# One inference step of a hybrid streaming encoder: the shifted copy of the bias table is made in four parts, early in the third stage

## Chip, cores and metric

The kernel runs on all 8 cores of one Trainium2 chip. Each core works on its own stream and its own two decode sequences, with the same weights and the same program, and no core talks to another. The metric is the device time of the slowest core, in microseconds.

## What is computed

One layer of an encoder, for a prompt of 4096 rows and 32 sample rows per core, width 1024:

```python
def layer_forward(x, mixer, norm_g, f1_g, f1_u, f1_d, w_in, ln_g, ln_b,
                  w_ba, w_bg, w_o, f2_g, f2_u, f2_d):
    x = x + 0.5 * rms_norm(swiglu(rms_norm(x, norm_g[0]), f1_g, f1_u, f1_d), norm_g[1])
    h = rms_norm(x, norm_g[2])
    q, k, v, u, gv, ga, gb = jnp.split(h @ w_in, SPLIT_POINTS, axis=-1)
    u = jax.nn.gelu(u, approximate=False)
    vn = layer_norm(jax.nn.gelu(gv, approximate=False), ln_g, ln_b)
    attn, gm, state = mixer(q, k, v, u, vn)
    merged = jax.nn.sigmoid(ga) * (attn @ w_ba) + jax.nn.sigmoid(gb) * (gm @ w_bg)
    x = x + rms_norm(merged @ w_o, norm_g[3])
    x = x + 0.5 * rms_norm(swiglu(rms_norm(x, norm_g[4]), f2_g, f2_u, f2_d), norm_g[5])
    return x, state
```

The attention in the mixer looks back over a window of 128 positions and adds a relative-position bias, one number per head and distance:

```python
def relative_bias(table, q_pos, k_pos):
    rel = k_pos[None, :] - q_pos[:, None]
    b = table[t5_bucket(rel)].astype(jnp.float32)
...
    s = jnp.einsum('...qhgd,...khd->...hgqk', q, k).astype(jnp.float32) * (HEAD_DIM ** -0.5) + bias
```

The feed-forward width is 2816 and there are 16 heads. Matmuls run in bf16, sums in f32.

## The kernel before

**Stages.** The prompt is cut into eight tiles of 512 rows. The kernel goes through a fixed list of stages, numbered k from 0. Stages 0, 1 and 2 run the first feed-forward on a pair of tiles each. Stage 3 (`LONE`) runs it on tile 6 and the sample rows. Then mixer stages (the first is stage 4, `FIRST_M`) alternate with feed-forward stages. `CONST` is `FIRST_M - 2`, stage 2, so it is the third stage.

**Pieces and the ring.** All weights are cut into pieces of 512 KB in bf16. A feed-forward stage has 33 of them (`PER`): pieces 0 to 21 are gate and up columns in turn, 22 to 32 the down product. They pass through a ring of six slots in SBUF. Stages from 1 on load them from the DRAM tensor `wsc` (line 1976): when TensorE is done with piece i, SyncE loads the piece six places later into the slot that came free. For a pair of tiles a piece is 32 matmuls of 128x512; in stage 3 it is half of that and the sample rows.

**Who fills `wsc`.** Stage 0 casts the first feed-forward's weights straight into the ring and writes them back to `wsc`. All others are cast from f32 by DMAs that GpSimd issues (line 1808, `convert`), two or three at each second gate group in stages 1 and 2, with at most eight of them under way.

**SyncE's order.** SyncE issues all other DMAs, in one order written out by hand: `ffn(k)` walks the pieces of a stage, and for each piece does the ring load first (it waits until TensorE has finished the piece), then whatever belongs to that place: stores of the previous stage's rows to `x1d` (line 1948) from piece 2 on, input loads (line 1934), transposes (line 1956), and last `bias_tables(k, i)`.

**The bias.** A small product in stage 0 leaves a table of 16 heads by 384 distances, which SyncE writes to the DRAM tensor `tsc` (line 1981). The mixer needs it with row p shifted by p. This shifted copy, `skew`, 128 x 16 x 256 in f32 (2 MB), is made by one DMA from DRAM to DRAM: for every head and every p it copies 256 numbers (1 KB) that start at 127 - p in the head's row. Its pattern has the 16 heads outermost. It is issued at piece 27 of the third stage. `skew` is read at the end of stage 3, into the tile `bias` (line 2012) and in eight small reads into `biasS` (line 1990), for the mixer stages behind it. The semaphore `skewed` guards both.

Of the kernel before, what the change touches and what calls it, by code (L numbers as in the profile page):

```python
# [37 lines left out]
class Marks:  # L38
# [6 lines left out]
    def up(self, name, *key, by=1):  # L45
        self.count[name] = self.count.get(name, 0) + by
        self.value[(name,) + key] = self.count[name]
        return by
# [91 lines left out]
CONST = FIRST_M - 2  # L140
# [125 lines left out]
def build_program(known=None):  # L266
# [37 lines left out]
    tsc = nc.dram_tensor("tsc", [16, 384], F32, kind="Internal").ap()  # L304
    skew = nc.dram_tensor("skew", [128, 16, 256], F32, kind="Internal").ap()
# [3 lines left out]
    with ExitStack() as es:  # L309
# [1610 lines left out]
        def sync_program(e):  # L1920
# [57 lines left out]
            def bias_tables(k, i):  # L1978
                if (k, i) == (0, 2):
                    w.wait_ge("tst")  # L1980
                    e.dma_start(out=tsc, in_=tst).then_inc(S["tsc"], up("tsc", by=16))
                elif (k, i) == (CONST, 27):
                    w.wait_ge("tsc")
                    e.dma_start(out=skew.rearrange("p h c -> h p c"),
                                in_=bass.AP(tensor=tsc.tensor, offset=127, ap=[[384, 16], [-1, 128], [1, 256]])).then_inc(
                        S["skewed"], up("skewed", by=16))
                elif (k, i) == (LONE, 31):
                    w.wait_ge("skewed")
                    for c in range(8):
                        e.dma_start(out=biasS[16 * c:16 * c + 16, :, :],  # L1990
                                    in_=bass.AP(tensor=skew.tensor, offset=c * 256,
                                                ap=[[4096, 16], [8 * 256, 2], [1, 144]])).then_inc(S["bsl"], up("bsl", by=16))
                elif (k, i) == (CONST, 6):
                    for two in range(2):
                        e.dma_start(out=tab[:].rearrange("p (g two) i -> p g two i", two=2)[:, :, two, :],
                                    in_=bsd.to_broadcast([128, 512]).rearrange("p (g i) -> p g i", g=4)).then_inc(
                            S["bsbl"], up("bsbl", by=16))
                elif (k, i) == (CONST, 14):
                    w.wait_ge("setup", "ws")
                    e.dma_start_transpose(out=wsT[:, :, :], in_=wsb.rearrange("p g j -> p (g j)")).then_inc(  # L2000
                        S["wst"], up("wst", "w", by=16))
                    e.dma_start_transpose(out=kTc[:, :, :], in_=ckb.rearrange("p s f -> p (s f)")).then_inc(
                        S["wst"], up("wst", "all", by=16))
                elif (k, i) == (CONST, 26):
                    w.wait_ge("wst", "all")
                    for s in range(2):
                        e.dma_start(out=wsTs[32 * s:32 * s + 16, :, :], in_=wsT[0:16, :, 0:16]).then_inc(
                            S["wstc"], up("wstc", by=16))
                elif (k, i) == (LONE, 29):
                    normed(FIRST_M)  # L2010
                    w.wait_ge("skewed")
                    e.dma_start(out=bias, in_=skew).then_inc(S["bias"], up("bias", by=16))
# [16 lines left out]
            def normed(k):  # L2029

                i, tt = subtiles(k)[-1]
                w.wait_ge("hb", k, 0, 3)
                w.wait_ge("hb", k, i, tt)
# [38 lines left out]
            def ffn(k):  # L2072
# [4 lines left out]
                for i in range(22 if st.star else 0, PER):  # L2077
# [47 lines left out]
                    if i == 28 and k < FIRST_M and k != LONE:  # L2125
                        normed(k + 1)
                        x_load(k, 0, "res")
                        if k < 2:
                            x_load(k, 1, "res")
                    bias_tables(k, i)  # L2130

            def mixer(k):
# [170 lines left out]
```

## Time and profile before

| | us |
|---|---|
| median of 3 runs | 2960.17 |
| lowest and highest run | 2956.49, 3055.26 |
| profiled execution: time | 2953.18 |
| profiled execution: span of the slowest core (core 3) | 2951.7 |
| spans of the eight cores | 2937.5 to 2951.7 |

The span goes from the first to the last instruction on a core. The time of an execution is that of the slowest core with what lies around it, here 1.5 us more. The rows further down come from this one profiled execution, on core 3 where no other core is named, in microseconds from the start of the span.

### The profile page before, as it was taken

What the parts mean: (1) busy time and instruction counts of PE and PEld (TensorE: products, weight loads), DVE (VectorE), ACT (ScalarE), POOL (GpSimd) and SP (SyncE); (2) the same over time, 40 slices, a digit from 0 to 9 for tenths busy, and PEclk for the clock granted to TensorE, in tenths of its full rate; (3) what the DMA queues carried; (4) which work ended last, traced back from release to release, by engine and by line L of the source; (5) the groups of instructions that cost most, each with busy time, mean ns of one, the idle gap of its engine ahead of it and who ended that gap; (6) DMA issues with size and microseconds to landing.
All of it is one profiled execution on the core that took longest, in us unless ns stands there. A gap on an engine that the chain in (4) does not pass through costs nothing.

```text
span 2951.7 us, 48662 instructions; the slowest of 8 cores (2937.5 to 2951.7 us)
## 1 busy us (share of the span) xinstructions
PE 2889.9 (98%) x16060; PEld 1353.4 (46%) x16060; DVE 1372.4 (46%) x2469; ACT 972.5 (33%) x2518; POOL 290.4 (10%) x407
## 2 busy tenths in 40 slices
PE   6999999999999999999999999999999999999997
PEld 3444444444544444444444444444444444444453
DVE  3213222222344644663654564465466365456432
ACT  2202212111225325514513523542551451353221
POOL 1110120110001011010010110101101001020100
PEclk9999999999999999999999999999999999999999
DMA  9998999999788988999789779778887977857662
GB/s 208 220 168 202 229 154 205 196 195 197 256 247 205 233 243 251 233 259 267 184 217 276 186 185 277 218 187 245 248 193 222 276 185 217 242 155 185 214 204 99
DMA packets 515029, 633.31 MB, mean 215 GB/s; under 512 B 305296, under 2 KB 390912, under 8 KB 514656
## 3 DMA queue, kind: packets, MB, share of 16 engines
q1 hardware_dynamic: 413264, 578.01, 71.5%
q0 software_dynamic: 101520, 52.17, 16.0%
q8 instruction: 136, 2.23, 0.3%
q14 instruction: 109, 0.89, 0.1%
HBM read 548.23 MB, written 104.78 MB: 221 GB/s over the span
## 4 chain that ended last, share of the span: by engine, by line
PE 89%; DMA 5%; SPq 3%; ACT 2%; issue 1%; DVE 1%; DVEq 0%; POOL 0%; ACTq 0%; POOLq 0%
PE ps L650 55%; PE ps L753 18%; PE ps L1096 4%; PE ps L1054 4%; PE ps L935 4%; DMA ring<-wsc 2%; SPq L1956 2%; PE ps L850 1%; PE ps L828 1%; ACT area L1225 1%; DMA x<-xp 1%; PE ps L699 1%; PE ps L902 0%; DMA hT<-post 0%; SPq L1976 0%
## 5 line engine op out<-in xcount | busy, mean ns | idle before, releaser
L650 PE MATMUL ps<-hT,ring 128*128 128x512 bf16 x7264 | 1616.0, 379 | 12.4 <-DMA ring<-wsc 8.1
L650 PEld LDWEIGHTS ps<-hT,ring 128*128 128x128 bf16 x7264 | 695.1, 98 | 824.2 <-issue 20.8
L753 PE MATMUL ps<-ring,area 128*128 128x512 bf16 x2816 | 613.6, 380 | 5.2 <-DVE post L1431 3.4
L753 PEld LDWEIGHTS ps<-ring,area 128*128 128x128 bf16 x2816 | 274.3, 98 | 339.0 <-issue 12.0
L1168 ACT ACTIVATE junk<-ps 128x512 bf16<-128x512 f32 (+1 forms) x198 | 116.4, 595 | 804.7 <-PE ps L753 479.2
L1485 DVE TENSOR_TENSOR area<-ps,sgt 128x512 bf16<-128x512 f32 x220 | 125.4, 589 | 405.3 <-PE ps L650 363.8
L1225 ACT ACTIVATE area<-sgt,nm 128x256 bf16<-128x256 f32 (+1 forms) x512 | 251.1, 493 | 90.0 <-DVE nm L1595 80.5
L1177 ACT ACTIVATE sgt<-ps 128x512 f32<-128x512 f32 x220 | 108.4, 515 | 434.4 <-PE ps L650 413.5
L1431 DVE TENSOR_TENSOR post<-ps,gpoF 128x512 f32<-128x512 f32 x104 | 68.2, 686 | 381.8 <-ACT junk L1168 342.0
L1716 DVE SCALAR_TENSOR_TENSOR post<-post,ps 128x512 f32<-128x512 f32 x176 | 119.8, 685 | 196.5 <-ACT post L1325 196.3
L650 PE MATMUL ps<-area,ring 128*128 128x512 bf16 x864 | 195.5, 379 | 0.0
L1586 DVE TENSOR_TENSOR sgt<-ps,x 128x1024 f32<-128x1024 f32 (+1 forms) x128 | 150.6, 1200 | 77.8 <-PE ps L828 77.8
L1325 ACT ACTIVATE post<-ps 128x512 f32<-128x512 f32 x176 | 103.3, 591 | 242.3 <-PE ps L650 242.2
L1595 DVE TENSOR_REDUCE nm<-sgt 128x4 f32<-128x1028 f32 (+1 forms) x128 | 151.2, 1197 | 0.0
L1725 DVE SCALAR_TENSOR_TENSOR area<-post,ps 128x512 bf16<-128x512 f32 x176 | 117.5, 681 | 34.3 <-PE ps L650 33.2
L1452 DVE SCALAR_TENSOR_TENSOR x<-post,rpost,x 128x1024 f32<-128x1024 f32 x80 | 98.4, 1280 | 69.1 <-DMA x<-x2d 54.9
L1149 ACT ACTIVATE junk<-x 128x1024 bf16<-128x1024 f32 x96 | 101.0, 1052 | 86.2 <-DVE x L1452 46.8
L650 PEld LDWEIGHTS ps<-area,ring 128*128 128x128 bf16 x864 | 83.5, 98 | 99.7 <-issue 0.7
L1843 POOL TENSOR_TENSOR dsk<-nm,sink 128x8 f32<-128x8 f32 x64 | 12.7, 199 | 1124.3 <-DVE nm L1595 1124.3
L1096 PE MATMUL ps<-ring,area 128*128 128x512 bf16 x512 | 112.3, 379 | 0.0
L935 PE MATMUL ps<-ring,hT 128*128 128x512 bf16 x512 | 112.3, 379 | 0.0
L1054 PE MATMUL ps<-area,ring 128*128 128x512 bf16 x512 | 112.3, 379 | 0.0
(185 smaller groups left out, 1873.0 us busy)
## 6 DMA issues: line engine op xcount, KB each, us to landing
ring<-wsc SPq DMA_DIRECT2D x660, 512.0 KB, 5.0
x<-x1d SPq DMA_DIRECT2D x16, 2048.0 KB, 11.6
x<-xp SPq DMA_DIRECT2D x13, 2048.0 KB, 16.5
wsc<-ring SPq DMA_DIRECT2D x33, 512.0 KB, 8.4
x2d<-x SPq DMA_DIRECT2D x32, 512.0 KB, 6.4
yp<-x SPq DMA_DIRECT2D x32, 512.0 KB, 5.4
x1d<-x SPq DMA_DIRECT2D x28, 512.0 KB, 11.7
x<-x2d SPq DMA_DIRECT2D x7, 2048.0 KB, 12.9
```

Of the source, the lines that this page charges most:

```text
L650: ins = e.matmul(out=out, lhsT=ring[:, slot, kc * 256 + lc * 128:kc * 256 + (lc + 1) * 128], rhs=rhs_of(kc), start=(kc == 0), stop=(kc == 7))
L753: ins = e.matmul(out=down_bank(k, i, half, tt), lhsT=act[:, fc, tt * 128:tt * 128 + 128], rhs=ring[:, sd, at + n * 512:at + (n + 1) * 512] ...
L935: ins = e.matmul(out=out, lhsT=hT[:, kc, tt * 128:(tt + 1) * 128], rhs=ring[:, slot, kcl * 512:(kcl + 1) * 512], start=(kc == 0), stop=(kc ...
L1054: ins = e.matmul(out=bank(k, 1, c % 4), lhsT=ring[:, slot, kc * 256 + (c % 2) * 128:kc * 256 + (c % 2 + 1) * 128], rhs=AT[:, kc, :], start ...
L1096: ins = e.matmul(out=down_bank(k, i, half, tt), lhsT=mTsp[:, kc * 64:kc * 64 + 128] if i else mT[:, kc, tt * 128:tt * 128 + 128], rhs=ring ...
L1168: e.activation(out=out[:P, 0:n], in_=down_bank(k, i, half, tt)[:P, 0:n], func=AF.Square, accum_out=pss[:P, half, c:c + 1]).then_inc(S["sqo ...
L1225: ins = e.activation(out=Pb[:, g % 2, h4 * 256 + lo:(h4 + 1) * 256], in_=negS[:, g % 2, h4, lo:256], func=AF.Exp, scale=-1.0, bias=nm[:, u ...
L1485: e.tensor_tensor(out=out, in0=up_at, in1=sg, op=ALU.mult).then_inc(S["act"], up("act", k, i, fc))
L1586: e.tensor_tensor(out=negS[:, g % 2, :, lo:256].rearrange("p (c h) x -> p c h x", c=2), in0=pair.rearrange("p (h c x) -> p c h x", c=2, h= ...
L1595: e.tensor_reduce(out=nm[:, u, 4 * p:4 * p + 4], in_=negS[:, g % 2, :, lo:257], axis=mybir.AxisListType.X, op=ALU.min).then_inc(S["ttr"], ...
L1716: e.scalar_tensor_tensor(out=t2b[:, i % 4, :], in0=t2b[:, i % 4, :], scalar=1.0, in1=rot_bank(k, (kind, i)), op0=ALU.add, op1=ALU.mult).th ...
L1725: e.scalar_tensor_tensor(out=actx[:, i, :], in0=t2b[:, i % 4, :], scalar=0.5, in1=rot_bank(k, (kind, i)), op0=ALU.mult, op1=ALU.mult).then ...
```

## The change

In the third stage, `bias_tables` no longer issues one DMA at piece 27. It issues a quarter of the copy, four heads, at each of the pieces 0, 1, 2 and 3, behind whatever else belongs to that piece. Each quarter raises `skewed` by 16, and the readers wait for the sum of the four. The bytes moved, their packets and their readers stay as they were.

```diff
@@ -1979,10 +1979,10 @@
                 if (k, i) == (0, 2):
                     w.wait_ge("tst")
                     e.dma_start(out=tsc, in_=tst).then_inc(S["tsc"], up("tsc", by=16))
-                elif (k, i) == (CONST, 27):
+                elif k == CONST and i < 4:
                     w.wait_ge("tsc")
-                    e.dma_start(out=skew.rearrange("p h c -> h p c"),
-                                in_=bass.AP(tensor=tsc.tensor, offset=127, ap=[[384, 16], [-1, 128], [1, 256]])).then_inc(
+                    e.dma_start(out=skew[:, 4 * i:4 * i + 4, :].rearrange("p h c -> h p c"),
+                                in_=bass.AP(tensor=tsc.tensor, offset=127 + 4 * i * 384, ap=[[384, 4], [-1, 128], [1, 256]])).then_inc(
                         S["skewed"], up("skewed", by=16))
                 elif (k, i) == (LONE, 31):
                     w.wait_ge("skewed")
```

## Rows read from the trace of the kernel before

**Rows 1.** The page's first part: engines, busy us, share of the span, instructions.

```profile
PE 2889.9 (98%) x16060; PEld 1353.4 (46%) x16060; DVE 1372.4 (46%) x2469; ACT 972.5 (33%) x2518; POOL 290.4 (10%) x407
```

**Rows 2.** The chain of waits, 440 to 900 us: start, duration, what.

```profile
494.75 151.95 PE ps L650 x704
...
695.20 9.29 SPq L1976
...
707.06 26.98 DMA ring<-wsc
```

**Rows 3.** Timeline of TensorE, 718 to 745 us: start, duration, idle time before.

```profile
727.90 1.89 PE L650 MATMUL ps<-hT,ring 128*128 128x512 bf16 x8 [1.31 <-DMA ring<-wsc]
...
734.28 3.38 PE L650 MATMUL ps<-hT,ring 128*128 128x512 bf16 x8 [2.38 <-DMA ring<-wsc]
```

**Rows 4.** Busy time by stretch: engines, then granted clock (PEclk), DMA share, GB/s.

```profile
734.00:736.00 2.00, 1.72 (x5) 0.69 (x6) 2.00 (x4) 0.00 (x0) 0.00 (x0) 0.63 0.68 264
736.00:738.00 2.00, 2.00 (x13) 0.80 (x12) 0.05 (x1) 0.18 (x1) 0.00 (x0) 0.52 0.19 78
```

**Rows 5.** TensorE's waits, 640 to 900 us, core 0 and then core 4.

```profile
PE ps L650 <- DMA ring<-wsc: 1.7, 1, 1.7
...
PE ps L650 <- DMA ring<-wsc: 2.7, 1, 2.7
```

**Rows 6.** The view of all cores: span and mean granted clock.

```profile
core 4: 2948.1 us, clock 0.998
```

**Rows 7.** Timeline of SyncE's queue, 686 to 742 us.

```profile
688.72 0.56 SPq L1984 DMA_DIRECT2D skew<-tsc  x1
```

**Rows 8.** DMA issues between 688 and 705 us: count, size, us to landing.

```profile
skew<-tsc SPq DMA_DIRECT2D x1, 2048.0 KB, 37.7
ring<-wsc SPq DMA_DIRECT2D x1, 512.0 KB, 9.5
...
x<-xp SPq DMA_DIRECT2D x1, 2048.0 KB, 28.2
ring<-wsc SPq DMA_DIRECT2D x1, 512.0 KB, 32.6
```

**Rows 9.** The table's write to DRAM: duration in ns, start in us.

```profile
L1981 SPq DMA_DIRECT2D tsc<-tab x1: 677/677/677, 35.1 to 35.1; - x1
```

**Rows 10.** Busy time by stretch, columns as in rows 4.

```profile
530.00:540.00 10.00, 10.00 (x48) 4.58 (x47) 5.06 (x6) 0.83 (x3) 1.43 (x2) 1.00 1.03 139
...
700.00:710.00 10.00, 10.00 (x48) 4.53 (x47) 0.00 (x0) 0.00 (x0) 0.00 (x0) 1.00 0.99 130
```

**Rows 11.** DMA queues in 700:710, 560:570, 520:530 (SyncE q1, GpSimd q0): packets, MB, share.

```profile
q1 hardware_dynamic: 878, 0.90, 64.3%
q0 software_dynamic: 792, 0.40, 34.3%
...
q0 software_dynamic: 761, 0.59, 54.9%
q1 hardware_dynamic: 771, 0.71, 26.7%
...
q1 hardware_dynamic: 572, 2.08, 69.4%
```

**Rows 12.** Timeline of GpSimd, 440 to 760 us.

```profile
510.91 2.65 POOL L1808 DMA_DIRECT2D wsc<-wba  x4 [11.58 <-PE ps L650]
...
552.35 0.84 POOL L1808 DMA_DIRECT2D wsc<-f2g  x1 [12.38 <-PE ps L650]
```

**Rows 13.** DMA issues near 543.2, 544.7, 553.7 and 557.0 us, as rows 8.

```profile
ring<-wsc SPq DMA_DIRECT2D x1, 512.0 KB, 11.3
...
tab<-bsd SPq DMA_DIRECT2D x2, 256.0 KB, 22.2
...
x<-xp SPq DMA_DIRECT2D x1, 2048.0 KB, 32.7
...
ring<-wsc SPq DMA_DIRECT2D x1, 512.0 KB, 32.8
```

**Rows 14.** Timeline of ScalarE, 540 to 625 us.

```profile
586.56 1.06 ACT L1149 ACTIVATE junk<-x 128x1024 bf16<-128x1024 f32 x1 [15.09 <-DMA x<-xp]
```

## The prediction

> **What bounds the kernel now.** I read the busy table first: TensorE is busy for 98% of the span [rows 1]. Only what makes TensorE wait, or slows its clock, can move the time. The chain of waits in the third and fourth stages comes next. It is matmuls back to back until 695 us; then it leaves TensorE, passes one weight load that SyncE took 9.29 us to issue, the 2 MB input load behind it, and a load that took 26.98 us to land [rows 2]. TensorE's order of work around 722 us shows what this costs: two waits for the weight ring, 1.31 and 2.38 us, and then eight matmuls in 3.38 us that take 1.89 us beside them [rows 3]. The granted clock says why: 0.63 and 0.52 for some 3.4 us after the wait, the lower of the two levels (1.2 GHz), and full before and after [rows 4]. So the late stall costs this core 1.31 + 2.38 + 1.49 = 5.2 us. Other cores pay less, 1.7 us on core 0 and 2.7 us on core 4, whose span is the second longest, 2948.1 us [rows 5, 6].
>
> The bias copy (2 MB, 2048 packets of 1 KB) is issued at 688.72 and takes 37.7 us to land. The ring load that was issued just before lands in 9.5 us, the next two in 32.6 and 27.0 us [rows 2, 7, 8]. Transfers of one queue are served in their order, and the ring's stand behind the copy.
>
> **What the change removes.** Without the copy at 688.72, SyncE is not held for 9.29 us, and the fourth stage's piece 1, issued at 695.2, finds an empty queue as its predecessor did: 9.5 to 12 us to land, about 707, for a use at 726.6. Piece 2 goes at 702 behind the 2 MB load. Even with the 28.2 us of that load [rows 8] it lands at 730, when it is needed at 730.5. Both waits go, and the slow clock after them: -5.2 us on core 3, -1.7 to -2.7 on the others. What is late next there is nothing nearer than these two.
>
> **What it adds.** Four issues, each after the ring load of pieces 0 to 3 of the third stage. That stage's gate and up matmuls start at 494.75 and take 151.95 us for 22 pieces [rows 2], so 6.91 us a piece. SyncE gets past piece i at 501.7, 508.6, 515.5 and 522.4, and a part goes then. An issue is 0.56 us [rows 7] in a queue of SyncE that waits for TensorE most of each 6.9 us: nothing by itself. The wait for the table in DRAM, which was written from 35 us on [rows 9], is long over, so it holds nobody. The stores of the previous stage start with piece 2 and stand ahead of parts 2 and 3; everything else on SyncE from then on stands behind: ring loads of pieces 7 and up, the table loads at 544, the 2 MB input load at 553.7.
>
> The price is in the DMA engines. They are full here already, a busy share of 1.03, like 0.99 in the copy's old place [rows 10]: GpSimd's weight conversions fill them. In 700 to 710 us SyncE's queue passed 878 packets, nearly all of the copy, while GpSimd's passed 792. In 560 to 570 us it was 771 against 761 [rows 11]. So where both have work each engine takes them in turn, one for one, and a copy packet with its partner costs 160 us of engine time (16 engines, 10 us) / 878 = 182 ns, 64.3% of it, 117 ns, its own.
>
> Now the term that decides. The old pattern's outermost dimension is 16 (heads); each new part's is 4. How a transfer with an outermost dimension of 4 is dealt out to the 16 engines, no row shows: all transfers on SyncE's queue in this kernel have 16 or more outermost. The bounds are:
> - **All 16 engines**, like the whole copy: 512/16 = 32 packets an engine, 32 x 0.182 = 5.8 us a part.
> - **Four engines**, one head each: 128 packets on each of four, 128 x 0.182 = 23.3 us a part, with the other twelve idle of it. The same four carry their share of every ring load, and a ring load counts as landed only when all its shares have.
>
> I take the second. Something in the pattern must be cut for the engines, and the row for the copy is in accord with its outermost dimension being cut, one head for each of 16; nothing in the trace speaks for a finer cut.
>
> The Trainium skill, "DMA: Bandwidth & Descriptors", section "Rules for kernel authors", says that the slowest dimension bounds the engines used, and that an outermost size c below 16 confines a transfer to at most c engines. By it the sum is the forecast's; if it doesn't hold here, it is the first rival's. This trace can't show it.
>
> **The sum with four engines.** In the queue, a 512 KB ring load or store is 8 packets of 4 KB an engine, about 2.2 us when taken in turn with GpSimd's (572 packets in 10 us in 520 to 530 us, 280 ns each [rows 11]). On the four engines, from 501.7:
> - ring 6, part 0, ring 7: 501.7 + 2.2 + 23.3 + 2.2 = 529; needed 543: no wait.
> - part 1, ring 8: 529 + 25.5 = 555, needed at 494.75 + 8 x 6.91 = 550: 5 us.
> - store, part 2, ring 9: 555 + 27.7 = 583, needed at 557: the wait has grown to 26 us.
> - store, part 3, ring 10: 583 + 27.7 = 610, needed at 563.8: 46 us.
> GpSimd's side of the turn thins out at the end: its issues wait for TensorE's gate groups (11 to 13 us of waiting before each batch [rows 12]), and a TensorE that stands still sends no more. The last 80 packets or so then cost 117 instead of 182 ns, 5 us less. I take 41 us. If the copy had the four engines to itself all along, it would be 4 x 128 x 0.117 = 60 us instead of 93, ring load 10 would land at 501.7 + 60 + 6 x 2.2 = 575, and the wait would be 11 us; that is the low end.
>
> Behind this the queue is still long: the bias rows for the gate (22.2 us to land), the input load (32.7), for which SyncE first waits until the previous stage's stores have landed, and ring load 14 (32.8) [rows 13]. Before, load 14, issued at 556.99, landed at 589.8 for a use at 591.4, and ScalarE waited 15.09 us for the input load, until 586.4, ahead of the evictions that TensorE needs by 591 [rows 13, 14]. Both have 1.6 us to spare. With 41 us of delay their use moves to 632; from the end of the backlog (615) the same 35 us as before (ring load 12, issued at 543.2, landed 11.3 us later, at 554.5 [rows 13], load 14 at 589.8) would give 650, with GpSimd's conversions mostly gone by then about 636. So 0 to 18 us, taken as 4. Four or five waits of over 2 us each bring the slow clock: 1.5 us each by rows 3, 6 us. Sum: -5.2 + 41 + 4 + 6 = +46 us; bounds -5 + 11 + 0 + 3 = +9 and -5 + 50 + 18 + 8 = +71.
>
> The profiled execution has a span of 2951.7 us and a time of 2953.2 us, 7.0 below the median of 2960.2. On the median's scale the forecast is 2960 + 46 = 3006; I round down to **3004**, as the copy's packets will meet less traffic with twelve engines clear of it.
>
> **Rival 1: all 16 engines, the wait moves.** Then 4 x 5.8 = 23 us of queue time fall into 501 to 543 us, where SyncE's queue has about 20 us free (2.2 of each 6.9 us used until 515, 4.4 until 529, nearly all of it after that). Some 3 to 8 us are carried past 544, where the queue is full until 600. Core 3 can spare 1.6 us: it waits about 4.5 us more, plus 1.5 of slow clock, against the 5.2 gained: +1, so 2961 (2958 to 2968). It would show as waits for ring load 14 or late evictions near 591.
>
> **Rival 2: all 16 engines, gain alone.** If less than 1.6 us is carried, only the late stall goes: -5.2 on core 3, and core 4 at 2948.1 - 2.7 is then no later: 2955. This is the rival on the other side. It is decided at 544 us, by whether the queue has drained when the table loads are issued. For it speaks the slack of 20 us and more that ring loads have until 544; against it, engines that are already full.
>
> **Rival 3: nothing is gained late.** GpSimd's conversions, pushed back by the copy's own engine time (2048 x 0.117 us / 16 = 15 us), could crowd the fourth stage's start in its place: waits at 727 and 734 stay, +0 to +5 beside what the early part costs: 2963.
>
> **How the numbers follow.** Four engines: 0.72, of which 0.1 lies above +59 us. Rival 1: 0.14, rival 2: 0.09, rival 3: 0.05. The first has its own range of 2975 to 3025. The 8-in-10 range must reach down to rival 2: 2954 to 3025. About 2% (59 us) is what a measurement tells from no change. Faster by over 2%: 0.01 (no rival gives it); slower by over 2%, the upper end of the forecast: 0.14; within 2%: 0.85.
>
> **What would show it.** In the changed kernel's profile: each part lands after 20 us or more, later ones after 60, and not after 8; TensorE waits for ring loads for some 40 us in all between 550 and 620 us, with the mean DMA share well under 1 there; a granted clock below 1 after each wait; no wait at 727 and 734 us of the old time. I am wrong if parts land within some 10 us of their issue (then a rival holds), or if GpSimd's packets don't alternate with the copy's on the four engines, which would shrink the 41 us towards 11.

## The result, and the profile after

The changed kernel takes 2988.27 us (median of 6 runs, lowest 2981.34) against 2963.55 us before (6 runs, lowest 2956.49). The ratio is 1.0088, 95% interval 1.0073 to 1.0104: slower by 26 us, less than 2% and well clear of zero. (Ratios here and below leave out executions in which the cores of one die were markedly slower at a lower clock, so they need not be the quotient of two medians.) The experiments were timed in three groups, each with its own executions of the kernel before. The profiled execution took 2981.49 us; every core is longer, by 23 to 41 us, and core 6 ends last.

TensorE's waits over the whole program, on core 6: in total, times, longest.

```profile
PE ps L650 <- DMA ring<-wsc: 30.4, 4, 12.3
PE ps L662 <- DMA tab<-ohd: 15.9, 1, 15.9
```

Before, the first line was 3.7 us at most on any core around the copy's old place. Where the new 29 us are, the timeline of TensorE shows, 540 to 612 us (idle time before in brackets); it answers to [rows 3]:

```profile
539.68 11.60 PE L650 MATMUL ps<-hT,ring 128*128 128x512 bf16 x52
563.08 9.74 PE L650 MATMUL ps<-hT,ring 128*128 128x512 bf16 x32 [11.80 <-DMA ring<-wsc]
585.10 8.98 PE L650 MATMUL ps<-hT,ring 128*128 128x512 bf16 x31 [12.28 <-DMA ring<-wsc]
598.86 13.50 PE L650 MATMUL ps<-hT,ring 128*128 128x512 bf16 x53 [4.78 <-DMA ring<-wsc]
```

The stage starts at 495.9 here, so piece 8 is due at 551.1, and pieces 8, 9 and 10 are the three that come late. On cores 2, 5 and 7, whose stage starts some 5 us earlier, only pieces 9 and 10 are late, by waits of 9.6 to 15.7 us. The granted clock after each wait, by stretches (columns as in [rows 4]):

```profile
563.00:565.00 2.00, 1.92 (x5) 0.74 (x6) 0.00 (x0) 0.00 (x0) 0.00 (x0) 0.50 0.28 68
565.00:567.00 2.00, 2.00 (x6) 0.73 (x5) 0.00 (x0) 0.19 (x1) 0.00 (x0) 0.50 0.22 48
...
570.00:572.00 2.00, 2.00 (x11) 0.87 (x9) 0.00 (x0) 0.72 (x2) 0.00 (x0) 1.00 1.36 198
```

A piece of 32 matmuls takes 9.74 us there and 6.91 at the full clock, so each wait costs this core 2 to 3 us more, 36 us with the waits. In the mean of the eight cores the waits are 27 us.

SyncE's queue (start, duration; it answers to [rows 7]):

```profile
503.42 0.78 SPq L1984 DMA_DIRECT2D skew<-tsc  x1
509.92 3.59 SPq L1976 DMA_DIRECT2D ring<-wsc  x1
513.56 0.61 SPq L1984 DMA_DIRECT2D skew<-tsc  x1
516.82 19.71 SPq L1976 DMA_DIRECT2D ring<-wsc  x1
536.62 1.80 SPq L1948 DMA_DIRECT2D x1d<-x  x1
538.47 1.39 SPq L1984 DMA_DIRECT2D skew<-tsc  x1
539.95 29.84 SPq L1976 DMA_DIRECT2D ring<-wsc  x1
569.88 0.97 SPq L1948 DMA_DIRECT2D x1d<-x  x1
570.90 1.05 SPq L1984 DMA_DIRECT2D skew<-tsc  x1
572.05 16.68 SPq L1976 DMA_DIRECT2D ring<-wsc  x1
```

The issue of a part is short, as forecast. The ring load behind it is not: it is held for 19.71, 29.84 and 16.68 us behind the second, third and fourth part. Those loads, at 509.9, 516.8, 540.0 and 572.1, took this long from issue to landing (it answers to [rows 8]; the profile has no landing time for the parts themselves):

```profile
ring<-wsc SPq DMA_DIRECT2D x1, 512.0 KB, 21.7
ring<-wsc SPq DMA_DIRECT2D x1, 512.0 KB, 46.0
ring<-wsc SPq DMA_DIRECT2D x1, 512.0 KB, 44.9
ring<-wsc SPq DMA_DIRECT2D x1, 512.0 KB, 26.4
```

The queues in 520 to 530 us and then in 580 to 590 us (q1 is SyncE's, q0 GpSimd's; packets, MB, share of the 16 engines), which answer to [rows 11]:

```profile
q0 software_dynamic: 1533, 0.76, 74.4%
q1 hardware_dynamic: 305, 0.46, 22.2%
...
q1 hardware_dynamic: 391, 0.57, 19.2%
q0 software_dynamic: 219, 0.11, 8.2%
```

In the second stretch GpSimd has almost nothing queued, SyncE has ring loads and the last part, TensorE stands idle until 585, and 73% of the engines' time is unused. Packets that could go to any of the 16 engines would hardly leave them empty; run 4 below tests this reading.

The late stall is gone, on all eight cores. The fourth stage's ring loads and the 2 MB input load, issued at 725 to 732 us, land in (it answers to [rows 8]):

```profile
x<-xp SPq DMA_DIRECT2D x1, 2048.0 KB, 9.0
ring<-wsc SPq DMA_DIRECT2D x2, 512.0 KB, 3.4
```

### The profile page after: what moved, and what is told of

Its sections match the earlier page's. It is cut to its first block, busy times and chain, and to the rows that moved or that the text cites. A ratio compares the mean times of both kernels' runs of the same rounds, so it can differ in the third digit from the quotient of the medians.

```text
span 2980.0 us, 48357 instructions; the slowest of 8 cores (2966.1 to 2980.0 us)
## 1 busy us (share of the span) xinstructions
PE 2878.0 (97%) x15752; PEld 1354.1 (45%) x16060; DVE 1374.1 (46%) x2469; ACT 972.1 (33%) x2518; POOL 291.1 (10%) x407
## 4 chain that ended last, share of the span: by engine, by line
PE 87%; DMA 5%; SPq 4%; ACT 2%; issue 1%; DVE 1%; DVEq 0%; POOL 0%; ACTq 0%; POOLq 0%
PE ps L650 53%; PE ps L753 18%; PE ps L1096 4%; PE ps L1054 4%; PE ps L935 4%; SPq L1976 2%; SPq L1956 2%; DMA ring<-wsc 1%; PE ps L850 1%; PE ps L828 1%; DMA ring<-f1g 1%; ACT area L1225 1%; DMA ring<-f1u 1%; DMA x<-xp 1%; PE ps L699 1%
## 6 DMA issues: line engine op xcount, KB each, us to landing
x<-x2d SPq DMA_DIRECT2D x7, 2048.0 KB, 13.1
```

## The experiments

Eleven kernels. Two theories stand against each other in most: **the dealing** (a part with four heads outermost sits on four engines) and **the place** (the copy's packets among GpSimd's casts on full engines, however dealt). "Waits" are TensorE's for ring loads, with those for ScalarE's evictions where named, read in the profiled execution, core by core.

**1. The same quarters, dealt to 16 engines** (dealing apart from place).

```diff
-                    e.dma_start(out=skew[:, 4 * i:4 * i + 4, :].rearrange("p h c -> h p c"),
-                                in_=bass.AP(tensor=tsc.tensor, offset=127 + 4 * i * 384, ap=[[384, 4], [-1, 128], [1, 256]])).then_inc(
+                    e.dma_start(out=skew[32 * i:32 * i + 32, :, :].rearrange("p h c -> h p c"),
+                                in_=bass.AP(tensor=tsc.tensor, offset=127 - 32 * i, ap=[[384, 16], [-1, 32], [1, 256]])).then_inc(
```

> Four quarters at the same four places, the same 512 packets of 1 KB each, but each quarter takes 32 of the 128 rows of all 16 heads, so the outermost dimension is 16 and not 4. Theory (a quarter with four heads outermost sits on four engines): each quarter is 32 packets an engine, lands in 8 to 15 us, SyncE is held for 1 to 2 us at most, TensorE's waits for ring loads of 29 us go to 0 to 5 us, the late stall stays away: ratio to before 0.998 to 1.002. Rival (the place is what costs: the engines are full there, however a part is dealt out): TensorE waits 25 us or more as in the changed kernel, ratio 1.007 to 1.010.

Measured: 1.0058 (1.0026 to 1.009). This ratio is too high for a typical execution: of the eight behind it, two took 2992.0 and 2993.1 us and six took 2961.0 to 2967.9, and the six alone give 1.0034, against a mean of 2954.1 us for the kernel before in this group. The four quarters landed in 16.3 us (median), the first in 12.2, and no wait of over 0.8 us falls on pieces 8 to 10. But a new pair of waits stands between 580 and 610 us, here on core 4, the slowest, in the timeline of TensorE:

```profile
588.42 9.63 PE L650 MATMUL ps<-hT,ring 128*128 128x512 bf16 x32 [5.34 <-DMA ring<-wsc]
605.11 1.86 PE L650 MATMUL ps<-hT,ring 128*128 128x512 bf16 x4 [7.06 <-ACT sgt L1177]
```

The timeline of ScalarE on the same core has the cause:

```profile
602.09 1.06 ACT L1149 ACTIVATE junk<-x 128x1024 bf16<-128x1024 f32 x1 [32.07 <-DMA x<-xp]
```

So both theories hold part of it. The dealing made the waits of pieces 8 to 10. The place makes others: the input load lands late, and the evictions behind it with it. Core 4 went on at 583.48 in the kernel before, after 11.89 us of waiting; core 3 at 586.56 after 15.09 [rows 14], in this run at 599.69 after 29.77. That is 13 to 19 us later. Over the cores TensorE's waits are 10 to 15 us, against 24 to 30.

**2. The whole copy at piece 0**, one transfer with 16 heads outermost.

```diff
-                elif (k, i) == (CONST, 27):
+                elif (k, i) == (CONST, 0):
```

> The whole copy as one transfer, 16 heads outermost, at piece 0 of the third stage. Theory: 128 packets on each of 16 engines, some 23 us in the queue with GpSimd's packets between; ring load 7 lands after about 32 us, just in time, so 0 to 3 us of waits and no late stall: ratio 0.998 to 1.002. Rival (place): the same 2048 packets at the same time cost the same as in the changed kernel, ratio 1.007 to 1.010. A third, that the backlog is carried to 544 us: 4 to 6 us of waits near 590 us on the slowest core.

Measured: 1.0033 (1.002 to 1.0047); waits between 0.9 us on core 1 and 20.3 us on core 3. The copy landed in 55.0 us (core 7), where the count of turns had 23. The size of the effect is between the two theories, and the spread between cores was in neither. In this place the whole copy is worse than at its old place, but better than quarters of heads, and as good as quarters of rows.

**3. Two halves of eight heads**, at pieces 0 and 1 (the changed kernel's issue with 8 for 4).

> Two transfers of eight heads at pieces 0 and 1. Theory (as many engines as heads): 128 packets on each of eight engines a part, 23 us each, 47 us in all against 93 by the turns: ring load 8 lands near 555 us for a use at 550, one wait of about 5 us and perhaps one near 590: TensorE waits 5 to 12 us, ratio 1.001 to 1.004, between the quarters and the whole. Rival (place alone): 25 us or more of waits, ratio 1.007 to 1.010. If eight heads were dealt to 16 engines: no waits, ratio 0.998 to 1.002.

Measured: 1.009 (1.0075 to 1.0105, from four executions), as slow as the changed kernel, where the dealing called for 1.001 to 1.004. On core 4 (TensorE's waits, 480 to 780 us):

```profile
PE ps L650 <- DMA ring<-wsc: 18.6, 1, 18.6
PE ps L650 <- ACT sgt L1177: 7.8, 1, 7.8
```

One long wait for piece 8, and then the place's wait for an eviction as in 1. My count of packets in turn is too kind to transfers this long: it gives 5 us for the first. So more heads in a part did not make it cheaper, and the number of engines alone doesn't set the price.

**4. The four quarters of heads at the old place**, all at piece 27.

> The four quarters of four heads, back to back at the copy's old place, piece 27 of the third stage. Theory: 512 packets on each of four engines from 689 us; in turn with GpSimd's until its last cast lands near 720 us, then alone at 56 ns a packet: done near 745 us. The fourth stage's pieces 1 and 2, needed at 727 and 730 us, come 15 to 25 us late: ratio 1.005 to 1.009. Rival (the early place is what costs, not the dealing): as the kernel before, 4 us of waits, ratio 0.999 to 1.001.

Measured: 1.0038 (1.0023 to 1.0052); waits of 2 to 8 us on seven cores and 16 on one. Less than the dealing called for, more than the kernel before. Its trace shows the dealing most plainly: core 3, queues in 705 to 715 us, when the casts are over and SyncE's queue holds the copy in front.

```profile
q1 hardware_dynamic: 793, 0.81, 24.6%
q0 software_dynamic: 23, 0.01, 0.8%
```

24.6% of 16 engines is four engines, fully busy: 10 us x 4 / 793 = 50 ns a packet. The whole copy with 16 heads outermost, alone in the fourth stage (run 6, core 0, 735 to 745 us), is this instead:

```profile
q1 hardware_dynamic: 1321, 1.41, 83.9%
```

**5. The whole copy in the first stage**, at piece 26, where the busy share was lower (condition `(0, 26)`, else as 2).

> The whole copy as one transfer, 16 heads outermost, at piece 26 of the first stage, where the engines' busy share was 0.59 to 0.83 and no cast is queued. Theory (what costs is a backlog on full engines; a quiet place costs nothing): 128 packets an engine at 56 to 70 ns, landed in 8 to 15 us, no wait by it; the late stall of 1.7 to 3.7 us and its slow clock go and nothing takes their place: ratio 0.998 to 0.9995. Rival (the late stall has another cause than the copy, for instance the 2 MB input load alone): waits at the fourth stage's start stay, ratio 0.9995 to 1.001.

Measured: 0.9961 (0.9933 to 0.9988), faster than the kernel before. Of the 21 executions of the kernel before in this group, 18 took 2962.0 to 2977.2 us and three 2992.1 to 3002.3; without the three the ratio is 0.9978. No wait is left at the fourth stage's start. The copy landed in 35.0 us, not 8 to 15, and three of eight cores wait 4.0 to 7.3 us for ring loads near 285 to 300 us; three wait 1.8 to 3.3 us for a ring load or an eviction near 595. The stretch was not free of casts, as the expectation has it: in 200 to 210 us (core 2) GpSimd's queue, which casts the down weights into the ring, passed 828 packets beside SyncE's 1687. But the engines had time left there, a share of 0.96, 0.71 and 0.53 in the three stretches of 10 us from 200 us in the kernel before.

**6. The whole copy in the fourth stage**, at piece 0 (condition `(LONE, 0)`).

> The whole copy as one transfer at piece 0 of the fourth stage, near 727 us, after the last cast has landed and behind the 2 MB input load. Theory: landed in 8 to 14 us, ring loads behind it 12 us late at most where they have 19 us to spare: no wait, ratio 0.998 to 0.9995. Rival: pieces of this stage are used twice as fast (3.85 us each), and waits of 2 to 6 us appear between 740 and 765 us: ratio 1.000 to 1.002.

Measured: 0.9976 (0.9937 to 1.0015), or 0.9981 without the same three executions. It landed in 26.0 us, and waits of 1.0 to 7.4 us for ring loads appear on six cores, of 0.2 us at most on the other two: the rival's wait.

**7. The quarters of heads in the fourth stage**, at pieces 0 to 3 (`k == LONE`), where GpSimd issues nothing.

> The four quarters of four heads each, at pieces 0 to 3 of the fourth stage, where GpSimd issues no casts. Theory (a quarter costs 23 us on its four engines only where GpSimd's packets alternate with it, and 56 ns a packet, 7 us a quarter, where it is alone): backlog ends near 762 us, ring load 10 comes up to 4 us late: waits of 0 to 6 us, ratio 0.9985 to 1.002. Rival (four engines cost the same with or without GpSimd's packets, 117 ns or more each): 60 us or more of backlog, waits of 20 us and more, ratio 1.006 to 1.009.

Measured: 0.9993 (0.9958 to 1.0028), or 1.0006 without the three; waits of 6.5 to 16.4 us. The ratio is in the theory's range, the waits are between the two.

**8. The changed kernel without casts beside the quarters.**

```diff
-  convert_some({1: 3 if j in (4, 8) else 2, 2: 3 if j % 3 == 2 else 2, 3: 0}[k])
+  convert_some({1: 3 if j in (4, 8) else 2, 2: 0 if j < 5 else 5 if j == 10 else 4, 3: 0}[k])
```

> The changed kernel with its four quarters where they are, but the third stage's 25 weight casts all issued from its sixth gate group on (four a group, five at the last), none in the first five, so that GpSimd's queue is empty while the quarters run. Theory (alternation with casts): quarters take 7 to 10 us each on their four engines, ring loads 8 to 10 come in time, the input load too; the casts end some 25 us later but still ahead of their readers: waits of 0 to 6 us, ratio 0.998 to 1.003. Rival (the four engines or SyncE's held issues are enough by themselves): 20 us or more of waits for ring loads 8 to 10, ratio 1.006 to 1.010.

Measured: 0.9987 (0.9953 to 1.002). Between 480 and 700 us none of the eight cores waits for a ring load or an eviction at all. SyncE's queue beside the same quarters (core 1), where the changed kernel had 19.71 and 29.84 us:

```profile
513.50 0.33 SPq L1976 DMA_DIRECT2D ring<-wsc  x1
513.89 0.60 SPq L1984 DMA_DIRECT2D skew<-tsc  x1
520.41 0.32 SPq L1976 DMA_DIRECT2D ring<-wsc  x1
...
521.26 0.60 SPq L1984 DMA_DIRECT2D skew<-tsc  x1
...
527.32 0.32 SPq L1976 DMA_DIRECT2D ring<-wsc  x1
```

In 510 to 520 us SyncE's queue has the engines to itself, with no packet of GpSimd's:

```profile
q1 hardware_dynamic: 951, 1.40, 45.1%
```

The same four-head quarters cost nothing in this place when GpSimd's packets don't take turns with them. The casts, pushed back, now crowd the fourth stage's start: waits of 8.5 to 13.1 us there, from 700 us on, which is rival 3's mechanism, made on purpose.

**9. Quarters of rows in the first stage**, at pieces 25 to 28, and **10.**, at pieces 0, 2, 4, 6 of the fourth.

> Quarters of 32 rows of all 16 heads, one each at pieces 25 to 28 of the first stage. Theory (a quiet place, and never more than 32 copy packets an engine ahead of a ring load): no wait at the fourth stage's start, and the waits of 4 to 7 us that the single early copy showed on some cores at the second stage's start gone or smaller: ratio 0.994 to 0.998. Rival (those waits come from the write-backs of that stage, not from the copy): they stay on half of the cores, ratio 0.996 to 0.999.

> Quarters of 32 rows of all 16 heads at pieces 0, 2, 4 and 6 of the fourth stage. Theory: each lands in 6 to 12 us, the queue drains between them, the one wait of 4 to 7 us near 758 us that the single transfer at piece 0 brought goes: waits of 0 to 2 us, ratio 0.996 to 0.999. Rival (the stage uses pieces twice as fast and its stores and loads fill the engines): a wait of 4 us or more stays, ratio 0.999 to 1.002.

Measured: 0.9975 (0.9963 to 0.9987) and 1.0003 (0.9992 to 1.0013). In 9 no core waits for a ring load or an eviction between 480 and 870 us; four still wait 2.8 to 5.1 us near 290 to 300 us. In 10 every core waits 4.4 to 8.0 us in the fourth stage: spreading didn't help there, and the rival stands.

**11. Quarters of rows, no casts beside them** (1 and 8 together).

> Quarters of 32 rows of all 16 heads at pieces 0 to 3 of the third stage, and no casts in that stage's first five gate groups (as in the run with the heads' quarters and no casts). Theory (what costs is the copy's packets taking turns with the casts'; without casts it is all one how many engines a quarter has): no waits between 480 and 700 us, about 9 us near the fourth stage's start where the casts now end, like its sister: ratio 0.997 to 1.001. Rival (the dealing costs by itself): this one is 0.3% or more faster than its sister's 0.9987.

Measured: 1.0004 (0.9994 to 1.0015), no wait between 480 and 700 us, 4.4 to 9.2 us later. It is no faster than its sister 8: without casts the third stage shows no difference by how the quarters are dealt. (The late waits are some 4 us shorter than in 8; the two were timed in different groups, and why is not shown.)

**What follows.** The loss has two parts. Some 0.3% comes from putting the copy among the casts on full engines (run 2, and run 1 by its six even executions); the changed kernel's 0.9% has the rest from the dealing. The recorded intervals of run 1 and the changed kernel, 1.0026 to 1.009 and 1.0073 to 1.0104, overlap by the two long executions of run 1; the waits, 10 to 15 us and 24 to 30 us, don't. In the third stage both parts need the casts (8, 11). In the fourth, where a piece is used twice as fast, waits come without casts, and they are longer for quarters of heads (7) than of rows (10). Runs 5 and 9 beat both kernels, the one before by 0.2 to 0.25%. The late stall accounts for only part of that: it is 1.7 to 5.2 us on a core, and 0.25% is 7 us. Where the rest comes from is not shown.

## Why the prediction was right, and where it was wrong

**Sign and mechanism: right.** The forecast was a longer time by waits for ring loads 8, 9 and 10 behind parts on four engines. Those three were late on five cores, and 9 and 10 on the other three. What the trace before could not show, run 4 now shows: 24.6% of the engines' time. The Trainium skill ("DMA: Bandwidth & Descriptors", "Rules for kernel authors") confines a transfer whose outermost size is below 16 to at most that many engines, here four. Run 4's trace agrees.

**Turns: partly right, partly by luck.** The sum's stage began 1 us earlier than core 6's. Ring load 7 landed at 531.6 where the sum had 529, which is right; ring load 8 at 562.8 against 555, 7 us too late; ring load 9 at 584.9 against 583. That last match is two misses that cancel, as the step from load 8 to load 9 took 22.1 us and not 27.7.

**The wait's size: too large.** The step that failed is the taking of 41 us, from ring load 10 at 610 less 5 us "at the end". It landed at 598.5, so piece 10 was 34 us late on core 6 and 30 in the mean of the eight cores, of which 24 to 30 us (27 in the mean) were waits and the rest the slow clock of the pieces before. GpSimd's side thinned out much sooner than in the last 80 packets. On core 6 its queue passed 346 packets in 560 to 570 us, 219 in 580 to 590 and 88 in 590 to 600, with one burst of 1816 between, from the issues at 567. Its issues, tied to TensorE's gate groups, stopped altogether while TensorE stood still. Its timeline (idle time before in brackets) is [rows 12] with the gaps grown from 12 us to 26 and 34:

```profile
567.27 0.85 POOL L1808 DMA_DIRECT2D wsc<-f2g  x1 [26.03 <-PE ps L650]
...
602.71 0.84 POOL L1808 DMA_DIRECT2D wsc<-f2g  x1 [33.72 <-PE ps L650]
```

And a copy packet on four working engines costs 50 ns (run 4), not the 117 of the first stretch of [rows 11]; the second stretch there has 771 packets for 26.7% of the engines, 55 ns each. In run 6, 16 engines without casts took 102 ns a packet (83.9% of 160 us / 1321), so the absence of turns alone does not make it 50. That the stall stopped the casts, and so shortened itself, is argued from these rows; run 8, with no casts there, has no wait at all, where the forecast's low end for that case was 11 us.

**The sum, like for like.** The 41 us are lateness of piece 10, which already holds the slow clock of the late pieces before it; the 6 us added for the slow clock count some 3 us twice. In means of the eight cores it is 30 us late, 2 us of slow clock behind the last wait (core 6) and 3 us gained late: +29 beside 28 us, the mean growth of the eight spans.

**The tail behind it (4 us): absent here.** With the casts held back by 15 to 36 us, the input load landed in 17.3 us. **Slow clock (6 us):** 2 to 3 us on core 6 for each of three waits, about 7. But "waits of over 2 us each bring the slow clock" is no rule: core 1 waited 2.22 us for piece 8 and kept the full clock, with 7.07 us for the next 32 matmuls. **The late gain (5.2 us at core 3):** it came, core 3 waits no more at the fourth stage's start. On the other seven cores only the wait, 1.7 to 2.7 us, was there to be gained; the mean is 3 us.

**Rivals 1 and 2: mis-sized too.** Run 1 is their kernel. The mechanism of rival 1 is what came, the input load behind a carried backlog, but with 13 to 19 us carried instead of 3 to 8: some 10 us (1.0034, by the six even executions) for the +1 us that it forecast, or the +8 at the top of its range. Its 20 us of free queue time counted the engines as idle whenever SyncE's queue was empty, when the casts in turn had them. Rival 2, gain alone, did not come at this place; a gain of its size, 0.2 to 0.25%, came in the first stage. Rival 3 did not come until runs 8 and 11 moved the casts.

**Open:** why eight heads a part (run 3) cost as much as four; why the single early copy (run 2) cost 0.9 us of waits on one core and 20.3 on another; and what held the copy's landing to 26 us in run 6, with no casts beside it. The profile doesn't name the engine of a packet, so a slow straggler can't be told from a slow queue.

## What to carry to other kernels

Before cutting a transfer, look at what dimension stands outermost afterwards: here a cut that left four there put the same bytes on a quarter of the engines, and later transfers of that queue waited for their share on them; eight cost no less (run 3). Move a large transfer to a stretch where the engines have time left, not merely to an earlier one; where the DMA share was near 1, even well-dealt packets were paid for later, by what had the least slack. When a stall also stops the work that competes for the engines, price the stall with the competitor gone.

## What the hardware showed that I had not expected

- The same 1 KB DRAM-to-DRAM packets pass at 50 ns an engine when four engines have them nearly alone (793 in 10 us, run 4), while 16 engines together, at 83.9% share, pass 1321 of all kinds in 10 us, 102 ns each (run 6). Four times the engines gave 1.7 times the packets.
- A ring load of 128 packets was held at its issue for 19.71 and 29.84 us behind parts of 512 packets on four engines, and for 0.32 us behind the same parts when no casts took turns with them (run 8). SyncE was stopped, with all that it had to issue.
- A longer wait brought no longer slow clock. After 16.10 us idle (changed kernel, core 3) the next 32 matmuls took 9.11 us, after 3.05 us (run 1, core 3) 10.00 us, both starting at a granted clock of 0.50; undisturbed they take 6.91. After 2.90 us (run 1, core 2) and 2.22 us (changed kernel, core 1) the clock stayed at 1.00 and they took 7.07 us, though 2.38 us before the change had brought it down [rows 3, 4].
